# Attention by couples of blocks with 256 queries moving, and finer waits where the layers meet

### What is the reference?

```python
def reference(x, ...):
    # layer 0
    x = x + retention_mixer(rmsnorm(x, a_norm_g), a_w_in, a_gn_g, a_w_o)
    x = x + swiglu_ffn(rmsnorm(x, a_ffn_norm_g), a_w_gu, a_w_down)
    k_pad, v_pad = shared_kv(x, kv_norm_g, w_kv, k_norm_g)        # k = rmsnorm per head
    # layer 1
    x = x + chunk_band_attention(rmsnorm(x, b_norm_g), b_w_q, b_q_norm_g, b_rel_bias, b_w_o, k_pad, v_pad)
    return x + swiglu_ffn(rmsnorm(x, b_ffn_norm_g), b_w_gu, b_w_down)

def chunk_band_attention(...):      # 16 heads of 64; chunks of 64 tokens
    # chunk i attends to its own chunk and the 8 before it
    sc = einsum('bthd,bshd->bhts', qi, kb) + bias[head, clip(distance, -256, 256)]
    p = softmax(where(valid, sc, -inf))
    o = einsum('bhts,bshd->bthd', p, vb)
    return o @ w_o
```

### What does the change do?

In attention two blocks of queries (a couple) are taken together. For each pair of heads there is a far unit (key blocks 2c-2, 2c-3 for all 256 queries, 2c-4 for the first 128) and a near unit (2c, 2c-1 for all 256, 2c+1 for the last 128). A unit's scores are 4 matmuls of 256 moving columns and 2 of 128, instead of 10 of 128. The couple has 16 steps as the two blocks had; projections are made one couple ahead, queries first, then keys, then values. The values are multiplied three steps behind the scores instead of two, from five buffers of probabilities instead of three. The bias of a near unit is added in three operations, that of a far unit in one. The two output products of the last couple come after the first four hidden tiles of the second FFN.

At the joints: in retention the output gain and the mask are loaded after the last input weight; the FFN's statistics are split into single squares spread over its tile, the FFN prepares the norms of attention's first blocks; weight loads of the FFN wait for one another; attention's weights are loaded during the last FFN tile; the down product waits for the last two hidden tiles only when it comes to them; the first tile of the FFN has buffers of its own for its third and fourth normed block. The core of the diff:

```diff
-            for tile, src in ((self.gA, T["gA"]), (self.tab, T["tab"]), (self.gn, T["gn"]), (self.mask, T["mask"])):
+            for tile, src in ((self.gA, T["gA"]), (self.tab, T["tab"])):
                 e.dma_start(out=tile[:], in_=src).then_inc(self.s_c, 16)
             self.sp_cs(e, 0)
             self.sp_hT(e, 0)
             self.sp_x(e, 1)
-            self.sp_xr(e, 0)
         if b < NB:
             self.sp_qkT(e, b)
         if b + 1 < NB:
@@ -451,6 +455,11 @@
             if b + 2 < NB:
...
+        if b == 0:
+            e.wait_ge(self.s_w[11], 16)
+            for tile, src in ((self.mask, T["mask"]), (self.gn, T["gn"])):
+                e.dma_start(out=tile[:], in_=src).then_inc(self.s_c2, 16)
+            self.sp_xr(e, 0)
...
             if n % 8 == 0:
-                e.wait_ge(self.d_a, (t + 1) * HC)
+                e.wait_ge(self.d_a, t * HC + HC - 2)
             for hc in range(HC):
+                if n % 8 == 0 and hc == HC - 2:
...
-        self.kT = [a("kT%d" % i, 128 + 2 * i, [128, KC, 128], BF16) for i in range(7)]
-        self.qT = [a("qT%d" % i, 142 + 2 * i, [128, KC, 128], BF16) for i in range(3)]
-        self.v = [a("v%d" % i, 148 + 2.0625 * i, [128, AH, 65], BF16) for i in range(7)]
-        self.PT = [a("PT%d" % i, 162.5 + 2.5 * i, [128, 1280], BF16) for i in range(3)]
-        self.on = [a("on%d" % i, 170 + 2 * i, [128, D], BF16) for i in range(2)]
-        self.oT = [a("oT%d" % i, 174 + 2 * i, [128, KC, 128], BF16) for i in range(2)]
+        self.kT = [a("kT%d" % i, 128 + 2 * i, [128, KC, 128], BF16) for i in range(8)]
+        self.qT = [a("qT%d" % i, 144 + 4 * i, [128, KC, 256], BF16) for i in range(2)]
+        self.v = [a("v%d" % i, 152 + 2.03125 * i, [128, AH, 65], BF16) for i in range(8)]
+        self.PT = [a("PT%d" % i, 168.25 + 2.5 * i, [128, 1280], BF16) for i in range(5)]
+        self.on = [a("on%d" % i, 180.75 + 2 * i, [128, D], BF16) for i in range(2)]
+        self.oT = [a("oT%d" % i, 184.75 + 2 * i, [128, KC, 128], BF16) for i in range(2)]
...
+    def keys(self, n):
+        c, near = n // 16, n % 2
+        first, second, single = (2 * c, 2 * c - 1, 2 * c + 1) if near else (2 * c - 2, 2 * c - 3, 2 * c - 4)
+        return first, second, single
...
-    def pe_scores(self, e, g):
-        b, u = g // 8, g % 8
-        if u == 0:
-            e.wait_ge(self.s_kT, 16 * (b + 1))
-            e.wait_ge(self.s_qT, 16 * (b + 1))
-        after(e, self.a_p, g - 1)
-        after(e, self.d_on, g - 2)
-        nr = self.nrel(g)
-        order = [(hp, rel) for rel in range(min(nr, 4)) for hp in range(2)]
-        if nr == 5:
-            order = [(0, 4)] + order + [(1, 4)]
-        for hp, rel in order:
+    def pe_scores(self, e, n):
+        c, u = n // 16, n % 16 // 2
+        first, second, single = self.keys(n)
+        sc = self.sc[n % 2]
+        if n % 16 < 2:
+            e.wait_ge(self.s_kT, 32 * (c + 1) if n % 2 else 32 * c)
+            e.wait_ge(self.s_qT, 32 * (c + 1))
+        after(e, self.a_p, self.units(n - 1))
+        after(e, self.d_on, n - 3)
+        tiles = [(hp, kb, hp * 512 + 256 * k, slice(0, 256)) for k, kb in ((0, first), (1, second)) if kb >= 0
+                 for hp in range(2)]
+        if single >= 0:
+            q = slice(128, 256) if n % 2 else slice(0, 128)
+            tiles = [(0, single, 1024, q)] + tiles + [(1, single, 1152, q)]
+        for hp, kb, c0, q in tiles:
             r = slice(hp * 64, hp * 64 + 64)
-            c0 = self.slot(hp, rel)
-            if (hp, rel) == (1, 4):
-                e.wait_ge(self.p_far, self.masked(g))
-            ins = e.matmul(self.sc[g % 2][:, c0:c0 + 128], self.kT[(b - rel) % 7][r, u, :], self.qT[b % 3][r, u, :],
+            if c0 == 1152:
+                e.wait_ge(self.p_far, self.singles(n))
+            ins = e.matmul(sc[:, c0:c0 + q.stop - q.start], self.kT[kb % 8][r, u, :], self.qT[c % 2][r, u, q],
                            start=True, stop=True)
-            if (hp, rel) == (0, 4):
+            if c0 == 1024:
                 ins.then_inc(self.p_far, 1)
         ins.then_inc(self.p_sc, 1)
...
+    def pe_pv(self, e, w):
+        c, u, j = w // 16, w % 16 // 2, w % 2
+        far, near = 16 * c + 2 * u, 16 * c + 2 * u + 1
+        if u == 0 and j == 0:
+            e.wait_ge(self.a_v, 4 * (c + 1))
             e.wait_ge(self.g_one, 1)
-        e.wait_ge(self.a_p, min(g + 2, 8 * self.NB))
-        after(e, self.g_ms, self.masked(g))
-        after(e, self.d_on, g - 1)
+        e.wait_ge(self.a_p, self.units(min(w + 3, 16 * self.NC)))
+        after(e, self.g_ms, self.masked(far))
+        after(e, self.d_on, w - 1)
+        parts = []
+        for n in (far, near):
+            first, second, single = self.keys(n)
+            if self.real(n):
+                parts += [(n, first, 128 * j, 512), (n, second, 256 + 128 * j, 512)]
+                if j == n % 2:
+                    parts += [(n, single, 1024, 128)]
+        parts = [p for p in parts if p[1] >= 0]
         for hp in range(2):
-            for rel in range(nr):
-                c0 = self.slot(hp, rel)
-                ins = e.matmul(self.pv[g % 2][:, hp * 65:(hp + 1) * 65], self.PT[g % 3][:, c0:c0 + 128],
-                               self.v[(b - rel) % 7][:, 2 * u + hp, :], start=rel == 0, stop=rel == nr - 1)
+            for k, (n, kb, c0, step) in enumerate(parts):
+                ins = e.matmul(self.pv[w % 2][:, hp * 65:(hp + 1) * 65],
+                               self.PT[n % 5][:, c0 + hp * step:c0 + hp * step + 128], self.v[kb % 8][:, 2 * u + hp, :],
+                               start=k == 0, stop=k == len(parts) - 1)
         ins.then_inc(self.p_pv, 1)
...
+    def pe_step(self, e, n):
+        if self.real(n):
+            self.pe_scores(e, n)
+        self.pe_filler(e, n, 0, KC // 2)
+        if 3 <= n < 16 * self.NC + 3:
+            self.pe_pv(e, n - 3)
+        self.pe_filler(e, n, KC // 2, KC)
+
+    def pe_filler(self, e, n, c0, c1):
+        c, s = n // 16, n % 16
+        if s < 12 and c + 1 < self.NC:
+            self.pe_in(e, 2 * c + 2 + s // 6, s % 6, c0, c1)
+        if s >= 12 and 1 <= c < self.NC:
+            self.pe_out(e, 2 * c - 2 + (s - 12) // 2, s % 2, c0, c1)
...
+        if n % 2 == 0:
+            e.tensor_tensor(two[:, :, 0:128], two[:, :, 0:128], bias[:, :, 256:384], ALU.add).then_inc(self.d_add, 1)
+            return
+        e.tensor_tensor(two[:, :, 0:256], two[:, :, 0:256], bias[:, :, 0:256], ALU.add)
+        if second >= 0:
+            e.tensor_tensor(two[:, :, 256:512], two[:, :, 256:512], bias[:, :, 128:384], ALU.add)
+        one = sc[:, 1024:1280].rearrange("p (a c) -> p a c", a=2)
+        e.tensor_tensor(one, one, bias[:, :, 0:128], ALU.add).then_inc(self.d_add, 1)
...
+    def dve_step(self, e, n):
+        c, s = n // 16, n % 16
+        if self.real(n):
+            self.dve_add(e, n)
+        if 3 <= n < 16 * self.NC + 3:
+            self.dve_pvnorm(e, n - 3)
+        for B, k in self.phases(n):
+            if k in (3, 4):
+                self.dve_kg(e, B, k - 3)
+            if k in (2, 3):
+                self.dve_rq(e, B, k - 2)
+            if k in (4, 5):
+                self.dve_rk(e, B, k - 4)
+        b, k = self.front(n)
+        if k == 2:
+            self.dve_h(e, b)
+        if s >= 13 and 1 <= c < self.NC:
+            self.dve_x(e, 2 * c - 2 + (s - 13) // 2, (s - 13) % 2)
+        if s == 0 and c >= 2:
+            self.dve_x(e, 2 * c - 3, 1)
...
+    def pool_step(self, e, n):
+        for B, k in self.phases(n):
+            if k in (1, 2):
+                self.pool_sq(e, B, k - 1)
+            if k == 5:
+                for i in range(2):
+                    self.pool_qm(e, B, i)
+            if k == 7:
                 for i in range(2):
                     self.pool_km(e, B, i)
-        if self.nrel(g) == 5:
-            self.pool_mask(e, g)
...
+    def sp_couple(self, e, c):
+        last = c + 1 >= self.NC
+        if c >= 2:
+            self.sp_store(e, 2 * c - 4)
+            self.sp_store(e, 2 * c - 3)
+        if c >= 1:
+            for j in range(2):
+                self.sp_xr(e, 2 * c - 2 + j)
+            for j in range(2):
+                self.sp_oT(e, 2 * c - 2 + j)
+        for j in range(2):
+            if not last:
+                self.sp_qT(e, 2 * c + 2 + j)
+                self.sp_kT(e, 2 * c + 2 + j)
+            if 2 * c + 4 + j < self.NB:
+                self.sp_hT(e, 2 * c + 4 + j)
+            if 2 * c + 6 + j < self.NB:
+                self.sp_x(e, 2 * c + 6 + j)
...
-        e.wait_ge(R.d_y, 4 * NB - 1)
         for hc in range(4):
+            if hc == 1:
+                e.wait_ge(R.d_y, 4 * NB - 1)
             F1.pe_gu(e, 0, hc)
         for half in range(2):
             R.pe_out(e, LAST, half)
@@ -1227,12 +1326,13 @@
             for i in range(6):
                 A.pe_in(e, b, i)
         e.wait_ge(F1.d_x, 8 * NT)
-        for g in range(G8 + 2):
-            A.pe_step(e, g)
```

(237 more changed lines are left out.)

285 lines of the change are left out of this document (117 added, 168 removed).

### Where does the old version spend its time?

The page is one execution under the profiler, slowest core; times in us unless marked ns, Lnnn a source line. Parts: engine busy times, 40 slices in busy tenths (PEclk is TensorE's granted clock), DMA queues, the critical chain, the costliest instruction groups (busy, mean ns, idle before and its releaser), DMA issues.

```text
span 3767.5 us, 60599 instructions; the slowest of 8 cores (3758.2 to 3767.5 us)
## 1 busy us (share of the span) xinstructions
PE 3577.4 (95%) x20280; PEld 1655.6 (44%) x20280; DVE 1458.9 (39%) x2361; ACT 1225.4 (33%) x2208; POOL 805.5 (21%) x997
## 2 busy tenths in 40 slices
PE   2899999999998999999999799999979999999999
PEld 0344444444443444444444345555544444444444
DVE  0455555555541222212222377777762222221221
ACT  0344444444442111221111366666652101121110
POOL 2333333333330112211100333333320000000000
PEclk9999999999999999999999999999989999999999
DMA  9877776544456565643312665555555222111220
GB/s 153 137 128 130 130 128 122 122 89 96 88 145 204 120 140 113 148 126 105 106 53 89 165 156 119 115 123 128 116 146 168 76 79 79 40 51 67 79 56 34
DMA packets 512331, 421.12 MB, mean 112 GB/s; under 512 B 381584, under 2 KB 447136, under 8 KB 508064
## 3 DMA queue, kind: packets, MB, share of 16 engines
q1 hardware_dynamic: 432912, 300.83, 32.6%
q0 software_dynamic: 79120, 116.41, 15.1%
HBM read 304.96 MB, written 108.00 MB: 110 GB/s over the span
## 4 chain that ended last, share of the span: by engine, by line
PE 86%; DMA 6%; issue 2%; ACT 2%; DVE 1%; SPq 1%; POOL 0%; ACTq 0%; DVEq 0%; POOLq 0%
PE psum L152 17%; PE psum L534 15%; PE psum L517 14%; PE psum L521 13%; PE psum L751 9%; PE psum L163 6%; PE psum L797 3%; PE psum L773 3%; DMA r_w<-a_w_in 2%; PE psum L815 2%; PE psum L190 1%; PE psum L197 1%; DMA f_xf<-x 1%; SPq L1101 1%; PE psum L188 1%
## 5 line engine op out<-in xcount | busy, mean ns | idle before, releaser
L152 PE MATMUL psum<-r_w,r_hT 128*128 128x512 bf16 x3072 | 702.0, 384 | 85.9 <-DMA r_hT<-r_h 54.3
L152 PEld LDWEIGHTS psum<-r_w,r_hT 128*128 128x128 bf16 x3072 | 301.4, 99 | 451.1 <-issue 103.8
L751 PE MATMUL psum<-a_w,a_hT 128*128 128x512 bf16 x1536 | 391.1, 380 | 27.2 <-DVE a_kg L933 19.4
L517 PE MATMUL psum<-f_hT,f_gu 128*128 128x512 bf16 x1408 | 335.9, 382 | 9.8 <-ACT f_sg L543 8.0
L882 ACT ACTIVATE a_PT<-psum 128x1280 bf16<-128x1280 f32 x224 | 276.9, 1236 | 205.2 <-DVE psum L955 178.1
L543 ACT ACTIVATE f_sg<-psum 128x512 f32<-128x512 f32 x176 | 104.4, 597 | 734.1 <-PE psum L517 734.0
L543 ACT ACTIVATE h_sg<-psum 128x512 f32<-128x512 f32 x176 | 104.4, 597 | 730.3 <-PE psum L517 730.2
L517 PE MATMUL psum<-h_hT,h_gu 128*128 128x512 bf16 x1408 | 334.3, 380 | 5.9 <-ACT h_sg L543 5.7
L521 PE MATMUL psum<-f_hT,f_gu 128*128 128x512 bf16 x1408 | 334.0, 380 | 0.0
L521 PE MATMUL psum<-h_hT,h_gu 128*128 128x512 bf16 x1408 | 333.2, 379 | 0.0
L534 PE MATMUL psum<-h_wd,h_a 128*128 128x512 bf16 x1408 | 305.2, 379 | 7.5 <-DVE h_a L574 7.5
(11 more groups left out here) (105 smaller groups left out, 3769.8 us busy)
## 6 DMA issues: line engine op xcount, KB each, us to landing
r_xf<-x SPq DMA_DIRECT2D x32, 512.0 KB, 6.3
r_xr<-x SPq DMA_DIRECT2D x32, 512.0 KB, 3.8
x<-r_xr SPq DMA_DIRECT2D x32, 512.0 KB, 6.3
f_xf<-x SPq DMA_DIRECT2D x32, 512.0 KB, 6.9
f_xr<-x SPq DMA_DIRECT2D x32, 512.0 KB, 4.1
x<-f_xr SPq DMA_DIRECT2D x32, 512.0 KB, 2.6
a_xf<-x SPq DMA_DIRECT2D x32, 512.0 KB, 5.1
a_xr<-x SPq DMA_DIRECT2D x32, 512.0 KB, 4.1
```

Of the source, the lines that this page charges most:

```text
L152: ins = e.matmul(self.pj[n % 3], self.hT[b % 2][:, c, :], self.w[i][:, c, :], start=c == 0, stop=c == KC - 1)
L517: ins = e.matmul(self.pg[n % 2], w[:, c, off:off + 128], self.hT[:, c, :], start=c == 0, stop=c == KC - 1)
L751: ins = e.matmul(self.pj[n % 2], self.hT[b % 2][:, c, :], self.w[m][:, c, half * 512:(half + 1) * 512], start=c == 0, stop=c == KC - 1)
```

### How long did it take before?

| | |
|---|---|
| time, median of 3 (lowest to highest) | 3772.52 us (3767.78 to 4306.85) |
| profiled execution: time, span of its slowest core | 3769.08 us, 3767.5 us |
| TensorE matmuls busy | 3577.4 us (95%) |
| VectorE, ScalarE, GpSimd busy | 39%, 33%, 21% |
| share of TensorE in the chain that ended last | 86% |
| granted TensorE clock, mean of the span, by core | 0.982 to 0.985 |
| score matmuls (L797), value matmuls (L815) | 2400 and 2400, busy 140.3 and 116.6 us |
| first wait of TensorE for r_hT; for r_w in all | 54.3 us; 31.6 us |

### What did the forecast say?

TensorE was taken to bound the kernel (95% busy, 86% of the chain of waits). 3772.5 - 18 (wide score matmuls) + 16 (VectorE stalls) - 30 (start and joints) gave about 3740 us, 8 times in 10 between 3705 and 3785.

### Faster or slower?

New time over old: 1.0102, so slower.

The changed kernel takes 3809.96 us against 3772.03 us of the kernel before (medians, measured side by side). The ratio is 1.0102 with a 95% interval of 1.009 to 1.0115: about 38 us slower, outside the forecast range and on the other side of no change. (Ratios use only executions in which neither die showed a lower clock; where such executions raise a median, the lowest time is given in its place.)

The account below looks back on a forecast made before the run.

Parts of the forecast that it names:

- The gain of wide matmuls: Attention's scores: 12 matmuls per head pair instead of 20, same columns, save 12 to 25 us; 18 in the sum.
- VectorE's three adds: Attention's near units: three bias adds, about 1.8 us, delay the exponential before the value matmuls; about 1 us per couple, 16 us.
- The strongest way to no gain: Attention: a couple's last key transpose, made in step 13 of 16, comes late; TensorE stalls 4 us a couple, giving 3795 us.
- The start and the joints: Kernel start and gaps between stages, where TensorE idles: 30 us back in all.
- The start: Kernel start, bound by its loads: 1.75 MB fewer ahead of the last weight are worth about 8 us.
- The join of retention and FFN: Between retention and the FFN, TensorE idles 12 us; 5 us expected back.
- the one ahead of attention: Gap ahead of attention, TensorE idles 20 us; 14 us expected back.
- the one behind it: Gap behind attention, TensorE idles 26 us; 3 us expected back.

### Why was the prediction wrong?

The prediction was 3740 us from 3772.5: 18 us off for the wider score matmuls, 16 us on for a late VectorE, 30 us off at the start and the joints. Measured are 3809.96 us.

**The main cause.** In attention the kernel has two output buffers, one for each of two blocks. Before, a block's output was transposed while the other buffer was filled. A couple fills both, so each must be emptied within the two steps between the end of its block's output and the next couple's first output into it; and the transposes stood in SyncE's queue behind two stores and two reloads of the residual, were issued late (1.5 us in the median) and ran beside the reloads (5.3 us to landing). VectorE stood still 53.7 us in 16 times, TensorE's scores waited for VectorE 90.7 us where they had waited 12.8, and in steady attention the granted clock fell from 1.00 to 0.95 to 0.98. With four buffers in place of two, and weight loads of the next stage made later to give them room, the kernel took 3750.6 us; with two buffers and only the transposes moved ahead in the queue, 3755.7 us. The prediction had no term for this wait: that is the step that made it miss. The Trainium skill says it as a rule, in "Trainium Kernel Development and Optimization", section Best Practices: double-buffer, so that DMA and compute overlap. The traces agree in part: without the second set some 60 us were lost, but with the transposes issued first all but about 5 of them came back without it.

**The gain of wide matmuls, 12 to 25 us: this step failed.** The argument was that ten score matmuls of 128 columns take 0.57 us, which less the 0.216 us of the last is 39 ns for each, while one of 256 columns takes 54 to 66 ns. The 39 ns are an average over a wait. In the kernel before, the first nine of the ten matmuls and the tenth are

```profile
2500.87 0.44 PE L797 MATMUL psum<-a_qT,a_kT 64*128 64x128 bf16 x9
2501.23 0.21 PE L797 MATMUL psum<-a_qT,a_kT 64*128 64x128 bf16 x1
```

Nine start within 0.22 us, 27 ns apart. The tenth starts 0.14 us after the ninth, because the kernel makes it wait (semaphore `p_far`) until the first has ended. At the start of attention, where the fifth key block is missing, there is no such wait in the kernel before:

```profile
2129.04 0.23 PE L797 MATMUL psum<-a_qT,a_kT 64*128 64x128 bf16 x2
2144.58 0.29 PE L797 MATMUL psum<-a_qT,a_kT 64*128 64x128 bf16 x4 [0.94 <-ACT a_PT L885]
2163.08 0.34 PE L797 MATMUL psum<-a_qT,a_kT 64*128 64x128 bf16 x6
2191.22 0.40 PE L797 MATMUL psum<-a_qT,a_kT 64*128 64x128 bf16 x8
```

Two more matmuls of 128 columns, one for each head, add 0.055 us. So two narrow ones cost the 54 ns that the forecast put down for one wide one: the price of the wide one was right, that of the narrow one was not, and nothing was left to save. The kernel after shows both the equal price (two of 256 columns take as long as four of 128) and the wait (two of 256 between two of 128 take as long as ten):

```profile
2126.82 0.28 PE L833 MATMUL psum<-a_qT,a_kT 64*128 64x256 bf16 x2 [0.45 <-DVE a_on L1050]
2095.32 0.57 PE L833 MATMUL psum<-a_qT,a_kT 64*128 64x128 bf16 x4
```

So the 0.57 us of a full unit do not depend on what lies between its first and its last matmul. With both stalls away, a kernel with ten narrow score matmuls took 3721.6 us where the one with wide ones took 3725.0. The Trainium skill gives, in "TensorE: Matmul & The Clock Gate", section Back-to-back issue gap, a sustained spacing of 81 ns for 128 columns and 131 ns for 512, by which wide matmuls are cheaper for each column. The traces here differ: one head's matmuls of 128 columns start 55 ns apart, those of 512 columns 216 ns apart, which is the same for each column; the measurement decides.

**VectorE's three adds, 16 us: they do hold TensorE up, but at another wait, and the size was too small.** With four output buffers, leaving one of the three bias adds out took 28.8 us off the stretch from the first to the last score matmul (731.9 to 703.1). The forecast had the value matmuls wait for the exponential behind the adds; those waits are 6.9 us in all with four buffers. The scores waited instead for the normalisation of the output, which VectorE does behind the adds: 104 waits, half of them under 0.3 us, the longest 1.8 us, 43.9 us in all. The PSUM bank shared by scores and value sums makes this the tighter of the two deadlines; the same pair stands among the waits before, with 12.8 us in 18 times.

**The strongest way to no gain, 3795 us, named a late transpose, but the wrong one.** It took the keys', made in step 13 of 16, and a stall of 4 us in each couple. TensorE waited for a transpose of keys once in the whole kernel, 5.3 us, ahead of attention's first scores. For the transposes of the output, which were not looked at, VectorE waited ten times that.

**The start and the joints, 30 us: 39 us came, spread otherwise.** The start gave 1.4 us instead of 8. The last input weight was there at 104.5 us instead of 114.0, as hoped, and then the chain goes on so:

```profile
93.57 10.88 DMA r_w<-a_w_in
104.51 0.33 SPq L461
104.88 10.92 DMA r_gn<-a_gn_g
```

The gain and the mask, now loaded behind that weight, share a semaphore, and VectorE's mask and GpSimd's product wait for both until 115.8 us. The join of retention and FFN gave 21.0 us instead of 5, the one ahead of attention 13.2 for 14, the one behind it 3.4 for 3. The join behind retention gained by waits that went away: before, it had 9.3 us for the retention state (L310), 6.6 us for ScalarE in the FFN's first tile and 5.8 us for the retention output (L316); afterwards 8.2 us of waits are left there in all. Left out of the forecast were the FFNs themselves, although the down product waited 0.9 us in each tile before, 7.5 us in each FFN, and hidden products waited for ScalarE 0.2 us a tile: their tiles became 1.4 us shorter each, 20 us in the two.

So the sum: 59 us came where 30 were expected, but attention's own stretch became 101 us longer where it was expected to be 2 shorter. Of those 101, four buffers took 66 away and leaving out an add 29 more; 6 are left. They are 11 for the same work, and the trace without either stall shows 8 of them beside one wait, that of the output products for VectorE's addition to the residual (9.4 us in place of 1.2).

### What carries over to other kernels?

When a unit of work is doubled, double what it fills, or empty it first: look at each buffer that one unit writes and another engine or a DMA reads, and count the steps between "whole" and "wanted again". In a queue that runs in order, put what others wait for ahead of stores and reloads that nobody waits for; here that one change of order was worth about 54 us without a byte of memory. Before a group's time is divided by its count to get a price for one, look whether a wait lies inside the group: nine matmuls in 0.44 us and a tenth 0.14 us late are 27 ns each and a wait, not ten of 39 ns. Groups of other sizes in the same trace show it (0.23, 0.29, 0.34 and 0.40 us for two, four, six and eight), before any change is written.

### What did the runs show that was not expected?

Score matmuls of two heads, in the two halves of TensorE's rows, showed no fixed price: each pair of 128 columns added 55 ns, and two of 256 columns took 0.28 us where four of 128 took 0.29. What holds a full unit at 0.57 us, in every kernel here, is the wait of its last matmul for its first. Without it ten would take about 0.45 us (0.40 for eight and 0.055 for two more, an estimate). That is about 0.1 us in each of some 230 units, perhaps 25 us, if nothing else then ends last; no run took the wait out, and why the kernel has it was not looked into.

A stall of some 2 us costs more than itself: after a wait of 1.94 us the granted clock fell to its lower level, and four matmuls of 512 columns took 1.90 us instead of 1.02. With the long stalls gone the clock in steady attention was 1.00 again, though short ones were still there (at most 0.8 us each, 6% of the stretch idle).
